# The last expert of a mixture block on Trainium2: token tiles normed earlier, the last product by column halves, the expert rows' chain in halves

## The chip, the cores and the metric

The program runs on one core of a Trainium2 chip. The metric is the device time of one execution in microseconds (us); less is better. A core has five engines that run their own instruction streams and meet at semaphores: PE (TensorE, matrix products), DVE (VectorE), ACT (ScalarE), POOL (GpSimd) and SP (SyncE), which here only issues transfers.

## What is computed

The block ends with a mixture of 16 experts and a norm over all 1024 tokens. Only this end is touched:

```
def expert_choice_ffn(h, router_w, w_gate, w_up, w_down):
    ...
    gates, idx = lax.top_k(jnp.swapaxes(aff, 1, 2), cap)
    xg = jax.vmap(lambda hb, ib: hb[ib])(h, idx)
    def expert(args):
        xe, wg, wu, wd = args
        return (jax.nn.silu(xe @ wg) * (xe @ wu)) @ wd
    ye = lax.map(expert, (jnp.swapaxes(xg, 0, 1), w_gate, w_up, w_down))
    ye = jnp.swapaxes(ye, 0, 1) * gates[..., None].astype(h.dtype)
    return jax.vmap(lambda ib, yb: jnp.zeros((n, dm), yb.dtype).at[ib.reshape(-1)].add(yb.reshape(-1, dm)))(idx, ye)
...
    x = x + g2[:, None] * expert_choice_ffn(h2, router_w[l], ...)
    return rmsnorm(x, final_g)
```

Each expert takes 128 of the 1024 tokens (1024 columns each), multiplies them with two weights of 1024 x 2816 and one of 2816 x 1024, and adds its rows to the stream. The last step divides every row by its root mean square and multiplies it with final_g.

## The kernel before, in words

Five stages follow one another; the last, `experts`, takes two thirds of the time. It goes over the experts e = 0 to 15, the first 15 in a loop, the last one (LAST) written out. The weights of one expert are cut into 18 units (n = 0 to 17). Units 0 to 3 hold gate and up columns 0 to 767, units 4 to 11 the other gate and up columns in three chunks, units 12 to 17 (DOWN = 12) the down weight; unit 17 is half as long as the units before it. All units from 4 to 16 hold 2 MB.

Every unit takes the same way. SP loads it into one of six buffers `w_raw` (lines 2139 and 2150), once PE has multiplied the unit six places earlier (`used`). ACT copies it rounded into one of three buffers `w_high` (line 2361) once PE is through with the unit three places earlier; DVE subtracts to get `w_low` (line 2426); PE multiplies tokens and weights in three products, high by high, high by low and low by high (lines 2311 to 2340). A unit of 2 MB has 24 matmuls of 512 columns. Between the units ACT applies silu and evicts, DVE multiplies gate and up, and PE turns the result (`transpose_act`, line 2296) for the down units; ACT and DVE split that too, into `a_high` and `a_low` (lines 2401 and 2476). Each engine does all of this in the order in which the code lists it: in step n, ACT makes the high part of unit n + 2 and DVE the low part of unit n + 1.

After the products DVE scales the expert's 128 rows (line 2483) and POOL adds them to the stream `scratch_moe` with an indirect transfer (line 2265), which signals `put`. In the last expert that is done otherwise. The stream without it is loaded in eight tiles of 128 tokens (`tile_load`, line 2219), each tile is squared and summed by ACT (`square`, line 2371), the root is taken by DVE and ACT together (`mean_of`, `root`), and the tile is multiplied with the inverse root and final_g: by DVE for tiles 0 to 4 and 7 (`normed`, line 2440), by ACT and POOL for tiles 5 and 6 (lines 2411 and 2274). SP stores the tiles (line 2222). POOL meanwhile fetches the 128 rows of the last expert from the stream (line 2271); DVE adds the products to them (line 2487), ACT squares and DVE norms them, and POOL writes them over their places in `out` (line 2277) after all eight stores have landed. The block ends with an all-engine barrier (line 2207), then a reset of the semaphores and one more barrier (lines 187 and 188).

In SP's queue the tiles 0 to 2 come just ahead of unit 17's load, tile 3 after the last gate-up product, tiles 4 to 7 after unit 12 is multiplied. ACT squares tiles 0 and 1 ahead of the high part of unit 16, tiles 2 and 3 ahead of that of unit 17, the others after the last high part.

Of the kernel before, what the change touches and what calls it, by code (L numbers as in the profile page):

```python
# [11 lines left out]
ALU = mybir.AluOpType  # L12
ACT = mybir.ActivationFunctionType
AX = mybir.AxisListType

P = 128
D = 1024
# [14 lines left out]
EPS = 1e-6  # L32
NE, FF, CAP = 16, 2816, 128
# [2119 lines left out]
def experts(k):  # L2153
# [32 lines left out]
    tile_at = (144, 148, 152, 182, 0, 4, 8, 12)  # L2186
    tile = [k.at(first, 4) for first in tile_at]
    tile_in = [k.sem(f"z_tile{m}") for m in range(8)]
    rows = k.at(178, 4)
    squares = ps[:, 4:6, :].rearrange("p b n -> p (b n)")  # L2190
    rows_in, ss, mean, rt, recip, scaled, by_dve, by_pool, stored, rows_done, rows_out, own = (
        k.sem("z_" + n) for n in ("rows_in", "ss", "mean", "sqrt", "recip", "scaled", "dve", "pool", "stored", "rows", "out", "own"))

    def experts_of(eng, body):

# [4 lines left out]
    def multiplied(e, n):  # L2200

        return e * UNITS + n + 1 + NS
# [1 line left out]
    def which(e):  # L2204
        return bass.ds(e, 1)

    with nc.Block() as block:
        @block.sync
        def _(sp):
            def loads(e, first):  # L2210
                for n in range(first, UNITS):
                    sp.wait_ge(used, multiplied(e, n - NS))
                    wt.load(sp, e, n)
            loads(0, NS)
            with sp.Fori(1, LAST) as e:
                loads(e, 0)

            def tile_load(m):
                sp.dma_start(tile[m], k.moe[m * P:(m + 1) * P, :]).then_inc(tile_in[m], 16)

            def store(m):
                sp.dma_start(k.out[0, m * P:(m + 1) * P, :], tile[m]).then_inc(stored, 16)
# [12 lines left out]
            for m in range(4, 8):  # L2235
                tile_load(m)
            for m in range(5):
                sp.wait_ge(by_dve, m + 1)
                store(m)
            for m in (5, 6):  # L2240
                sp.wait_ge(by_pool, m - 4)
                store(m)
            sp.wait_ge(by_dve, 6)
            store(7)
            sp.wait_ge(stored, 128)

        @block.gpsimd
        def _(pool):
# [3 lines left out]
            def tokens(e, last):  # L2252
# [19 lines left out]
                for i, m in enumerate((5, 6)):  # L2272
                    pool.wait_ge(scaled, i + 1)
                    nc.gpsimd.tensor_tensor(tile[m], tile[m], k.bc[:, k.FG, :], ALU.mult).then_inc(by_pool, 1)
                pool.wait_ge(rows_done, 2)
                pool.wait_ge(stored, 128)
# [5 lines left out]
        def _(pe):  # L2282
# [16 lines left out]
            def products(e, last_e):  # L2299
                pe.wait_ge(xev, e + 1)  # L2300
                for n in range(UNITS):
# [27 lines left out]
                    else:  # L2329
                        d = wt.down_order[n - DOWN]  # L2330
                        pe.wait_ge(alo, e * NCW + d // 2 + 1)
                        if n == DOWN:
                            pe.wait_ge(yev, e + 1)
                        for i in range(tiles[d]):
# [21 lines left out]
        def _(act):  # L2356
# [9 lines left out]

            def square(m):
                act.wait_ge(tile_in[m], 16)
                if m:
                    act.wait_ge(ss, m)  # L2370
                nc.scalar.activation(squares, tile[m], ACT.Square, accum_out=k.rstd[:, m:m + 1]).then_inc(ss, 1)

            def root(first, last, n):
                act.wait_ge(mean, n)
                nc.scalar.activation(k.rstd[:, first:last], k.rstd[:, first:last], ACT.Sqrt).then_inc(rt, 1)

            def step(e, last_e):
                for n in range(UNITS):
                    if last_e and n == UNITS - 4:
                        act.wait_ge(alo, NE * NCW)  # L2380
                        square(0)
                        square(1)
                    if last_e and n == UNITS - 3:
                        square(2)
                        square(3)
                    if n == 4:
                        act.wait_ge(used, multiplied(e, 3))
                        nc.scalar.activation(sg[:, 0:768], gate(0), ACT.Silu).then_inc(silu, 1)
# [13 lines left out]
                    if n == XT_AT + 1 and not last_e:  # L2402
                        high_tokens(e + 1)
                if last_e:
                    root(0, 4, 1)
                    for m in range(4, 8):
                        square(m)
                    root(4, 8, 2)
                    act.wait_ge(recip, 1)
                    for m in (5, 6):  # L2410
                        nc.scalar.activation(tile[m], tile[m], ACT.Copy, scale=k.rstd[:, m:m + 1]).then_inc(scaled, 1)
                    act.wait_ge(rows_done, 1)
                    act.wait_ge(ss, 8)
                    nc.scalar.activation(squares, ye, ACT.Square, accum_out=k.rstd[:, 8:9]).then_inc(ss, 1)
                    root(8, 9, 3)

            act.sem_inc(hi_done, 2)
            high_tokens(0)
# [3 lines left out]
        def _(dve):  # L2422
# [8 lines left out]

            link = Links(dve, own)

            def mean_of(first, last, n):
                dve.wait_ge(ss, n)
                r = k.rstd[:, first:last]
                nc.vector.tensor_scalar(r, r, 1.0 / D, EPS, ALU.mult, ALU.add).then_inc(mean, 1)

            def normed(m):
                nc.vector.scalar_tensor_tensor(tile[m], tile[m], k.rstd[:, m:m + 1], k.bc[:, k.FG, :], ALU.mult, ALU.mult).then_inc(by_dve, 1)  # L2440

            def last_rows():
                dve.wait_ge(rt, 1)
                link(nc.vector.reciprocal(k.rstd[:, 0:4], k.rstd[:, 0:4]))
                for m in range(3):
                    dve.wait_ge(tile_in[m], 16)
                    normed(m)
                mean_of(4, 8, 8)
                dve.wait_ge(tile_in[3], 16)
                normed(3)  # L2450
                dve.wait_ge(rt, 2)
                nc.vector.reciprocal(k.rstd[:, 4:8], k.rstd[:, 4:8]).then_inc(recip, 1)
                dve.wait_ge(recip, 1)
                dve.wait_ge(tile_in[4], 16)
                normed(4)

            def step(e, last_e):
                for n in range(UNITS):
                    if last_e and n == UNITS - 2:
                        mean_of(0, 4, 4)  # L2460
# [16 lines left out]
                    if n == XT_AT + 1 and not last_e:  # L2477
                        low_tokens(e + 1)
                if last_e:
                    last_rows()  # L2480
                dve.wait_ge(used, multiplied(e, UNITS - 1))
                dve.wait_ge(idxr, 2 * e + 1)
                nc.vector.scalar_tensor_tensor(ye, ps[:, 6:8, :].rearrange("p b n -> p (b n)"), k.gate_t[:, which(e)], k.bc[:, k.G2, :], ALU.mult, ALU.mult).then_inc(yev, 1)  # L2483
                if last_e:
                    dve.wait_ge(yev, NE + 1)
                    dve.wait_ge(rows_in, 16)
                    nc.vector.tensor_tensor(ye, ye, rows, ALU.add).then_inc(rows_done, 1)  # L2487
                    dve.wait_ge(tile_in[7], 16)
                    normed(7)
                    mean_of(8, 9, 9)  # L2490
                    dve.wait_ge(rt, 3)
                    link(nc.vector.reciprocal(k.rstd[:, 8:9], k.rstd[:, 8:9]))
                    nc.vector.scalar_tensor_tensor(ye, ye, k.rstd[:, 8:9], k.bc[:, k.FG, :], ALU.mult, ALU.mult).then_inc(rows_done, 1)

            dve.sem_inc(yev, 1)
            low_part(0, 0)
# [47 lines left out]
```

## Time and profile before

| | us |
|---|---|
| median of 3 runs | 2382.81 (2382.73 to 2383.91) |
| the profiled execution's own time | 2382.54 |
| its span, first to last instruction | 2380.8 |
| PE busy in the span | 2263.1 (95%) |
| DVE busy | 1934.8 (81%) |
| ACT busy | 1364.3 (57%) |
| POOL busy | 318.7 (13%) |
| mean granted clock of PE | 0.978 |

All starts below are microseconds from the start of the span. The profiled execution takes 1.74 us more than its span and lies 0.27 us below the median. In row views, L2361 is line 2361 of the kernel before; PEld is PE's weight load; SPq and POOLq are the queues of SP and POOL, where issues, waits and drains stand. Granted clock 1.00 is 2.4 GHz, 0.50 is 1.2 GHz.

### The profile page before, as it was taken

To read this page: it belongs to the slowest core of one execution; us is meant where nothing else is said; L and a number is where in the kernel's file an instruction comes from. 1 tells how busy PE (TensorE), PEld (TensorE's weight loads), DVE (VectorE), ACT (ScalarE), POOL (GpSimd) and SP (SyncE) were. 2 spreads that over 40 slices of the span, in tenths; PEclk is the share of its full clock that TensorE was granted. 3 is DMA by queue.
4 is the path that set the end of the run, shared out by engine and by line. 5 is a ranking of instruction groups with operands and counts; after the bars stand their busy time and mean duration, and the time that the engine had idled before them with its cause. 6 is when DMAs were issued, how large, how long until landed. Compare 5 with 4: busy or idle time off the path is not lost.

```text
span 2380.8 us, 27682 instructions
## 1 busy us (share of the span) xinstructions
PE 2263.1 (95%) x10710; PEld 1756.0 (74%) x10710; DVE 1934.8 (81%) x1338; ACT 1364.3 (57%) x884; POOL 318.7 (13%) x190
## 2 busy tenths in 40 slices
PE   8998999999999559999999999999999999999997
PEld 2335778875658448888888888888888888888885
DVE  5867798857965678988888889888888898898887
ACT  3035222252242246777777767767777677687676
POOL 1636100000000000210211202202102012022011
PEclk9999999999999779999999999999999999999998
DMA  8667345466642558999999999999999999999997
GB/s 294 251 257 292 111 111 146 115 243 240 241 167 89 216 191 342 390 357 409 368 368 410 356 370 410 356 387 388 361 408 365 369 410 355 370 410 355 398 381 289
DMA packets 201521, 734.81 MB, mean 309 GB/s; under 512 B 15202, under 2 KB 61186, under 8 KB 181429
## 3 DMA queue, kind: packets, MB, share of 16 engines
q1 hardware_dynamic: 193054, 702.42, 76.4%
q0 software_dynamic: 5328, 21.50, 3.1%
q10 hardware_dynamic: 3080, 10.09, 1.2%
q8 instruction: 38, 0.62, 0.1%
q14 instruction: 21, 0.17, 0.0%
HBM read 686.79 MB, written 47.17 MB: 308 GB/s over the span
## 4 chain that ended last, share of the span: by engine, by line
PE 63%; DVE 0%; DMA 0%; issue 0%; POOL 0%; DVEq 0%; POOLq 0%
PE psum L2340 20%; PE psum L2326 10%; PE psum L2328 10%; PE psum L2327 10%; PE psum L2311 4%; PE psum L2312 4%; PE psum L2313 4%; PE psum L2296 2%; PE psum L2285 1%; DVE arena L2440 0%; DVE w_low L2426 0%; DMA out<-arena 0%; DVE arena L2487 0%; DVE arena L2483 0%; DVE x_low L2430 0%
## 5 line engine op out<-in xcount | busy, mean ns | idle before, releaser
L2426 DVE TENSOR_TENSOR w_low<-w_raw,w_high 128x4096 fp32r<-128x4096 f32 (+2 forms) x288 | 1164.3, 4065 | 73.2 <-ACT w_high L2361 66.7
L2361 ACT ACTIVATE w_high<-w_raw 128x4096 fp32r<-128x4096 f32 (+2 forms) x286 | 958.2, 3354 | 396.7 <-PE psum L2340 177.3
L2326 PE MATMUL psum<-w_high,x_high 128*128 128x512 f32 x1024 | 403.9, 394 | 0.1
L2328 PE MATMUL psum<-w_high,x_low 128*128 128x512 f32 x1024 | 399.3, 390 | 0.0
L2327 PE MATMUL psum<-w_low,x_high 128*128 128x512 f32 x1024 | 398.6, 389 | 0.0
L2326 PEld LDWEIGHTS psum<-w_high,x_high 128*128 128x128 f32 x1024 | 192.6, 188 | 44.1 <-DVE w_low L2426 5.6
L2328 PEld LDWEIGHTS psum<-w_high,x_low 128*128 128x128 f32 x1024 | 192.2, 188 | 41.0
L2327 PEld LDWEIGHTS psum<-w_low,x_high 128*128 128x128 f32 x1024 | 192.4, 188 | 38.7
L2340 PE MATMUL psum<-w_high,a_high 128*128 128x512 f32 x704 | 219.8, 393 | 0.0
L2340 PE MATMUL psum<-w_low,a_high 128*128 128x512 f32 x704 | 217.2, 390 | 0.0
L2340 PE MATMUL psum<-w_high,a_low 128*128 128x512 f32 x704 | 217.0, 389 | 0.0
L2264 POOL TENSOR_TENSOR arena<-arena 1x1 f32<-1x1 f32 x15 | 47.2, 3147 | 1102.6 <-DVE arena L2483 1102.6
L2311 PE MATMUL psum<-w_high,x_high 128*128 128x512 f32 x384 | 152.0, 396 | 2.6 <-DVE x_low L2430 2.6
L2340 PEld LDWEIGHTS psum<-w_high,a_low 128*128 128x128 f32 x704 | 132.1, 188 | 27.9
L2340 PEld LDWEIGHTS psum<-w_low,a_high 128*128 128x128 f32 x704 | 132.2, 188 | 27.9
L2312 PE MATMUL psum<-w_low,x_high 128*128 128x512 f32 x384 | 150.3, 391 | 0.0
L2313 PE MATMUL psum<-w_high,x_low 128*128 128x512 f32 x384 | 150.1, 391 | 0.0
L2340 PEld LDWEIGHTS psum<-w_high,a_high 128*128 128x128 f32 x704 | 130.1, 188 | 25.1
L2476 DVE TENSOR_TENSOR a_low<-psum,a_high 128x1024 fp32r<-128x1024 f32 (+1 forms) x48 | 54.5, 1136 | 72.2 <-ACT a_high L2401 72.2
L1128 PE MATMUL psum<-p_xhigh,p_whigh 128*128 128x512 f32 x256 | 101.9, 398 | 0.0
L1129 PE MATMUL psum<-p_xlow,p_whigh 128*128 128x512 f32 x256 | 99.8, 390 | 0.0
L1130 PE MATMUL psum<-p_xhigh,p_wlow 128*128 128x512 f32 x256 | 99.8, 390 | 0.0
(376 smaller groups left out, 3092.1 us busy)
## 6 DMA issues: line engine op xcount, KB each, us to landing
w_raw<-in_ex_w_down SPq DMA_DIRECT2D x80, 2048.0 KB, 13.1
w_raw<-in_ex_w_gate SPq DMA_DIRECT2D x64, 2048.0 KB, 13.7
w_raw<-in_ex_w_up SPq DMA_DIRECT2D x64, 2048.0 KB, 16.3
w_raw<-in_ex_w_gate SPq DMA_DIRECT2D x64, 768.0 KB, 4.5
w_raw<-in_ex_w_up SPq DMA_DIRECT2D x64, 768.0 KB, 5.9
arena<-in_mod_w SPq DMA_DIRECT2D x24, 1024.0 KB, 6.9
w_raw<-in_ex_w_down SPq DMA_DIRECT2D x16, 1024.0 KB, 9.6
scratch_spec<-arena SPq DMA_DIRECT2D x8, 1024.0 KB, 11.6
```

What stands on the lines that cost most here:

```text
L1128: nc.tensor.matmul(o, whigh[n % NW][:, kk], high[:, kk, t], start=kk == 0, stop=False)
L1129: nc.tensor.matmul(o, whigh[n % NW][:, kk], low[:, kk, t], start=False, stop=False)
L1130: last = nc.tensor.matmul(o, wlow[n % NW][:, kk], high[:, kk, t], start=False, stop=kk == KD - 1)
L2311: nc.tensor.matmul(o, xt_h[:, x], h[:, f], start=kk == 0, stop=False)
L2312: nc.tensor.matmul(o, xt_h[:, x], l[:, f], start=False, stop=False)
L2313: last = nc.tensor.matmul(o, xt_l[:, x], h[:, f], start=False, stop=kk == KD - 1)
L2326: nc.tensor.matmul(o, xt_h[:, x], h[:, f], start=kk == 0, stop=False)
L2327: nc.tensor.matmul(o, xt_h[:, x], l[:, f], start=False, stop=False)
L2328: last = nc.tensor.matmul(o, xt_l[:, x], h[:, f], start=False, stop=kk == KD - 1)
L2340: last = nc.tensor.matmul(ps[:, 6 + half, :], x[:, a], m[:, i * D + half * 512:i * D + (half + 1) * 512], start=begins and first, stop=end ...
L2361: nc.scalar.activation(high[n % NHI][:, 0:w], raw[n % NS][:, 0:w], ACT.Copy).then_inc(hi_done, 1)
L2426: nc.vector.tensor_tensor(low[n % NS][:, 0:w], raw[n % NS][:, 0:w], high[n % NHI][:, 0:w].bitcast(F32), ALU.subtract).then_inc(lo_done, 1)
```

## The change

It changes only what the last expert does with the tiles and its rows, and the block's end:

- Tiles 0 to 2 are loaded ahead of unit 8, after a wait for the `put` of expert 14; squared by ACT ahead of the high parts of units 9, 10 and 11; normed by DVE in steps 12 to 14; stored early (`early_out`).
- Tiles 3 and 4 are loaded ahead of unit 17 and squared ahead of the high part of unit 15; tiles 5 and 6 are squared ahead of that of unit 17; tile 7 after it. DVE norms all eight tiles; POOL and ACT none.
- The first three squares use the result banks of the down products as scratch, so PE waits for them at unit 12.
- PE multiplies unit 17 first for columns 0 to 511, then for columns 512 to 1023, and signals each half (`half_down`). DVE, ACT and the norm of the rows follow by halves.
- The tiles have other places in the on-chip memory.
- The block is opened with `no_gpsimd_drain=True`, which leaves out POOL's drain ahead of the barrier at its end.

The core of the diff:

```diff
-    with nc.Block() as block:
+    with nc.Block(no_gpsimd_drain=True) as block:
...
             for n in range(UNITS):
                 sp.wait_ge(used, multiplied(LAST, n - NS))
-                if n == UNITS - 1:
+                if n == 8:
                     sp.wait_ge(put, 16 * LAST)
                     sp.wait_ge(xtr, LAST + 1)
                     for m in range(3):
                         tile_load(m)
+                if n == UNITS - 1:
+                    for m in (3, 4):
+                        tile_load(m)
                 wt.load(sp, LAST, n)
             sp.wait_ge(amul, NE * NCW)
-            tile_load(3)
+            tile_load(5)
             sp.wait_ge(used, multiplied(LAST, DOWN))
-            for m in range(4, 8):
+            for m in (6, 7):
                 tile_load(m)
...
+                        if n == DOWN and last_e:
+                            pe.wait_ge(ss, 3)
+                        if n == UNITS - 1 and last_e:
+                            for half in range(2):
+                                for i in range(tiles[d]):
...
+                                    nc.tensor.matmul(o, at_h[:, a], h[:, w], start=False, stop=False)
+                                    nc.tensor.matmul(o, at_h[:, a], l[:, w], start=False, stop=False)
+                                    last = nc.tensor.matmul(o, at_l[:, a], h[:, w], start=False, stop=i == tiles[d] - 1)
+                                last.then_inc(half_down, 1)
+                            return
...
-                    if last_e and n == UNITS - 4:
-                        act.wait_ge(alo, NE * NCW)
-                        square(0)
-                        square(1)
-                    if last_e and n == UNITS - 3:
-                        square(2)
+                    if last_e and n in (7, 8, 9):
+                        square(n - 7)
+                    if last_e and n == 11:
+                        root(0, 3, 1)
+                    if last_e and n == 13:
                         square(3)
+                        square(4)
+                    if last_e and n == 14:
+                        root(3, 5, 2)
+                    if last_e and n == 15:
+                        square(5)
+                        square(6)
...
+                    if last_e and n in (12, 13, 14):
+                        normed(n - 12)
+                    if last_e and n == 14:
+                        mean_of(3, 5)
+                    if last_e and n == 15:
+                        inverted(3, 5, 2)
+                        normed(3)
```

How the order on two engines changes. First ACT in the last expert, from the high part of unit 14 (buffer w_raw_79) on; w_raw_80, 81 and 82 hold units 15, 16 and 17. Before:

```order
L2361 ACTIVATE w_high_76<-w_raw_79 128x4096
L2361 ACTIVATE w_high_74<-w_raw_80 128x4096
L2401 ACTIVATE a_high<-psum 128x1024
L2371 ACTIVATE psum,arena<-arena 128x1024 x2
L2361 ACTIVATE w_high_75<-w_raw_81 128x4096
```

And now:

```order
L2374 ACTIVATE w_high_76<-w_raw_79 128x4096
L2389 ACTIVATE psum,arena<-arena 128x1024 x2
L2374 ACTIVATE w_high_74<-w_raw_80 128x4096
L2424 ACTIVATE a_high<-psum 128x1024
L2393 ACTIVATE arena<-arena 128x2
L2374 ACTIVATE w_high_75<-w_raw_81 128x4096
```

The two squares (tiles 0 and 1 before, 3 and 4 now) have moved from ahead of unit 16 to ahead of unit 15, and ahead of the eviction a_high.

Second SP, whose rows are the transfers of the last expert in the order of issue; w_raw_79 appears for unit 8 and again for unit 14. Before:

```order
L2150 DMA w_raw_78<-in_ex_w_up 128x4x1024
L2150 DMA w_raw_79<-in_ex_w_gate 128x4x1024
L2150 DMA w_raw_80<-in_ex_w_gate 128x4x1024
L2150 DMA w_raw_81<-in_ex_w_up 128x4x1024
L2150 DMA w_raw_82<-in_ex_w_up 128x4x1024
```

And now:

```order
L2150 DMA w_raw_78<-in_ex_w_up 128x4x1024
L2221 DMA arena<-scratch_moe 128x1024 x2
L2221 DMA arena<-scratch_moe 128x2x512
L2150 DMA w_raw_79<-in_ex_w_gate 128x4x1024
L2150 DMA w_raw_80<-in_ex_w_gate 128x4x1024
L2150 DMA w_raw_81<-in_ex_w_up 128x4x1024
```

Three tile loads now stand between the loads of unit 7 and unit 8.

## Rows read from the trace of the kernel before

**Rows 1.** Chain of waits from 2355 on: start, us, what held the end.

```profile
2354.90 8.63 PE psum L2340 x38
2363.53 0.02 issue
2363.55 1.29 DVE arena L2483
...
2364.87 1.88 DVE arena L2487
2366.75 3.29 DVE arena L2440
...
2370.05 2.84 DMA out<-arena
...
2372.93 0.79 issue
```

**Rows 2.** Timeline of ACT: start, us, line, output<-input, [idle before <-what ended it].

```profile
2294.34 3.64 ACT L2361 ACTIVATE w_high<-w_raw 128x4096 fp32r<-128x4096 f32 x1 [3.32 <-DMA w_raw<-in_ex_w_up]
...
2338.12 3.63 ACT L2361 ACTIVATE w_high<-w_raw 128x4096 fp32r<-128x4096 f32 x1 [1.81 <-PE psum L2340]
2341.66 1.00 ACT L2401 ACTIVATE a_high<-psum 128x1024 fp32r<-128x1024 f32 x1
...
2356.90 1.03 ACT L2371 ACTIVATE psum<-arena 128x1024 f32<-128x1024 f32 x1
...
2358.14 1.03 ACT L2371 ACTIVATE psum<-arena 128x1024 f32<-128x1024 f32 x1
```

**Rows 3.** Timeline of SP's queue: issues of unit 8 and of tiles 0, 1.

```profile
2282.61 0.37 SPq L2150 DMA_DIRECT2D w_raw<-in_ex_w_gate  x1
...
2332.61 0.80 SPq L2219 DMA_DIRECT2D arena<-scratch_moe  x2
```

**Rows 4.** Transfers issued at 2327.17 (unit 16), 2332.61 (tile 0): KB, us to landing.

```profile
w_raw<-in_ex_w_down SPq DMA_DIRECT2D x1, 2048.0 KB, 12.1
...
arena<-scratch_moe SPq DMA_DIRECT2D x1, 512.0 KB, 7.9
```

**Rows 5.** Timeline of POOL: its first instruction after expert 14's rows have landed.

```profile
2290.85 0.18 POOL L2267 TENSOR_TENSOR arena<-arena 128x1 int32<-128x1 int32 x1 [7.96 <-DMA scratch_moe<-arena]
```

**Rows 6.** Timeline of DVE in the last expert and behind its products.

```profile
2290.80 0.95 DVE L2472 TENSOR_TENSOR arena<-arena,psum 128x768 f32<-128x768 f32 x1
...
2342.69 1.22 DVE L2476 TENSOR_TENSOR a_low<-psum,a_high 128x1024 fp32r<-128x1024 f32 x1 [1.90 <-ACT a_high L2401]
2343.84 4.42 DVE L2426 TENSOR_TENSOR w_low<-w_raw,w_high 128x4096 fp32r<-128x4096 f32 x1
...
2362.08 1.29 DVE L2440 SCALAR_TENSOR_TENSOR arena<-arena 128x1024 f32<-128x1024 f32 x1
...
2369.95 0.14 DVE L2437 TENSOR_SCALAR arena<-arena 128x1 f32<-128x1 f32 x1
...
2370.56 1.28 DVE L2493 SCALAR_TENSOR_TENSOR arena<-arena 128x1024 f32<-128x1024 f32 x1
```

**Rows 7.** Timeline of PE: first two matmuls of unit 15.

```profile
2349.75 0.62 PE L2340 MATMUL psum<-w_high,a_high 128*128 128x512 f32 x2
```

**Rows 8.** Windows behind the last matmul: width, PE busy, granted clock, DMA share, GB/s.

```profile
2367.00:2367.50 0.50, 0.00 (x0) 0.51 1.04 426
```

**Rows 9.** Timeline of PE where expert 0 starts: first and tenth matmul.

```profile
861.08 0.79 PE L2311 MATMUL psum<-w_high,x_high 128*128 128x512 f32 x1 [2.63 <-DVE x_low L2430]
...
865.08 0.44 PE L2311 MATMUL psum<-w_high,x_high 128*128 128x512 f32 x1
```

**Rows 10.** Lines 2207 and 187, POOL's queue: ns min/median/max, first to last start.

```profile
L2207 POOLq DRAIN  x1: 2675/2675/2675, 2377.3 to 2377.3; - x1
...
L187 POOLq DRAIN  x5: 88/111/158, 209.6 to 2380.1; - x5
```

**Rows 11.** POOL's last transfer, issued at 2373.73: us to landing.

```profile
out<-arena POOLq DMA_INDIRECT x1, 3.3
```

More of the change, by code:

```diff
@@ L2185, in experts @@
     LAST = NE - 1
-    tile_at = (144, 148, 152, 182, 0, 4, 8, 12)
-    tile = [k.at(first, 4) for first in tile_at]
+    split = k.at(182, 24).rearrange("p (h n) -> p h n", h=2)[:, :, 1024:1536]
+    halves = lambda ap: ap.rearrange("p (h n) -> p h n", h=2)
+    tile = [halves(k.at(144, 4)), halves(ye), split] + [halves(k.at(first, 4)) for first in (148, 152, 182, 0, 4)]
     tile_in = [k.sem(f"z_tile{m}") for m in range(8)]
     rows = k.at(178, 4)
-    squares = ps[:, 4:6, :].rearrange("p b n -> p (b n)")
-    rows_in, ss, mean, rt, recip, scaled, by_dve, by_pool, stored, rows_done, rows_out, own = (
-        k.sem("z_" + n) for n in ("rows_in", "ss", "mean", "sqrt", "recip", "scaled", "dve", "pool", "stored", "rows", "out", "own"))
+    FG = halves(k.bc[:, k.FG, :])
+    DP = 1.0 / D
+    rows_in, ss, mean, rt, by_dve, stored, rows_done, rows_out, own, half_down, premul, inverse, early_out = (
+        k.sem("z_" + n) for n in ("rows_in", "ss", "mean", "sqrt", "dve", "stored", "rows", "out", "own", "half", "premul", "inverse", "early"))
     def experts_of(eng, body):
@@ L2271, in tokens @@
                 pool.indirect_dma_start(rows, None, k.moe, bass.IndirectOffsetOnAxis(ap=k.idx_now, axis=0)).then_inc(rows_in, 16)
[L2272 to L2276, printed above, removed]
+                pool.wait_ge(early_out, 48)
+                pool.wait_ge(rows_done, 4)
+                pool.wait_ge(stored, 80)
                 pool.indirect_dma_start(k.out[0], bass.IndirectOffsetOnAxis(ap=k.idx_now, axis=0), ye, None).then_inc(rows_out, 16)
@@ L2368, in square, with root @@
                 act.wait_ge(tile_in[m], 16)
+                b = 6 if m < 3 else 0
+                if m < 3:
+                    act.wait_ge(yev, NE)
+                if m == 3:
+                    act.wait_ge(silu, NE * NCW)
                 if m:
                     act.wait_ge(ss, m)
-                nc.scalar.activation(squares, tile[m], ACT.Square, accum_out=k.rstd[:, m:m + 1]).then_inc(ss, 1)
-            def root(first, last, n):
+                nc.scalar.activation(ps[:, b:b + 2, :], tile[m], ACT.Square, accum_out=k.rstd[:, m:m + 1]).then_inc(ss, 1)
+            def root(first, last, n, scale=1.0):
                 act.wait_ge(mean, n)
-                nc.scalar.activation(k.rstd[:, first:last], k.rstd[:, first:last], ACT.Sqrt).then_inc(rt, 1)
+                nc.scalar.activation(k.rstd[:, first:last], k.rstd[:, first:last], ACT.Sqrt, scale=scale).then_inc(rt, 1)
             def step(e, last_e):
                 for n in range(UNITS):
-                    if last_e and n == UNITS - 4:
-                        act.wait_ge(alo, NE * NCW)
-                        square(0)
-                        square(1)
-                    if last_e and n == UNITS - 3:
-                        square(2)
-                        square(3)
+                    if last_e and n in (7, 8, 9):
[3 more added lines that the diff above has]
+                    if last_e and n == 13:
+                        square(3)
+                        square(4)
[4 more added lines that the diff above has]
+                        square(6)
                     if n == 4:
@@ L2404, in step @@
                 if last_e:
[L2405 to L2415, printed above, removed]
+                    square(7)
+                    root(5, 8, 3)
+                    for h in range(2):
+                        act.wait_ge(rows_done, h + 1)
+                        act.wait_ge(ss, 8 + h)
+                        nc.scalar.activation(ps[:, 4 + h, :], ye[:, 512 * h:512 * h + 512], ACT.Square, accum_out=k.rstd[:, 8 + h:9 + h]).then_inc(ss, 1)
+                    root(8, 9, 4, DP)
+                    act.wait_ge(premul, 1)
+                    act.wait_ge(inverse, 4)
+                    nc.scalar.activation(ye[:, 0:512], ye[:, 0:512], ACT.Copy, scale=k.rstd[:, 8:9]).then_inc(rows_done, 1)
             act.sem_inc(hi_done, 2)
@@ L2432, in _, with mean_of, inverted @@
             link = Links(dve, own)
-            def mean_of(first, last, n):
-                dve.wait_ge(ss, n)
+            def mean_of(first, last):
+                dve.wait_ge(ss, last)
                 r = k.rstd[:, first:last]
-                nc.vector.tensor_scalar(r, r, 1.0 / D, EPS, ALU.mult, ALU.add).then_inc(mean, 1)
+                nc.vector.tensor_scalar(r, r, DP, EPS, ALU.mult, ALU.add).then_inc(mean, 1)
+            def inverted(first, last, n):
+                dve.wait_ge(rt, n)
+                nc.vector.reciprocal(k.rstd[:, first:last], k.rstd[:, first:last]).then_inc(inverse, 1)
+                dve.wait_ge(inverse, n)
@@ L2439, in normed @@
             def normed(m):
-                nc.vector.scalar_tensor_tensor(tile[m], tile[m], k.rstd[:, m:m + 1], k.bc[:, k.FG, :], ALU.mult, ALU.mult).then_inc(by_dve, 1)
+                dve.wait_ge(tile_in[m], 16)
+                nc.vector.scalar_tensor_tensor(tile[m], tile[m], k.rstd[:, m:m + 1], FG, ALU.mult, ALU.mult).then_inc(by_dve, 1)
             def last_rows():
[L2443 to L2455, printed above, removed]
+                r = k.rstd[:, 8:9]
+                cols = [slice(512 * h, 512 * h + 512) for h in range(2)]
+                dve.wait_ge(idxr, 2 * LAST + 1)
@@ new lines, in last_rows @@
+                dve.wait_ge(early_out, 48)
+                for h in range(2):
+                    dve.wait_ge(half_down, h + 1)
+                    link(nc.vector.scalar_tensor_tensor(ye[:, cols[h]], ps[:, 6 + h, :], k.gate_t[:, LAST:NE], k.bc[:, k.G2, cols[h]], ALU.mult, ALU.mult))
+                    dve.wait_ge(rows_in, 16)
+                    nc.vector.tensor_tensor(ye[:, cols[h]], ye[:, cols[h]], rows[:, cols[h]], ALU.add).then_inc(rows_done, 1)
+                dve.wait_ge(ss, 9)
+                nc.vector.tensor_tensor(ye[:, cols[0]], ye[:, cols[0]], k.bc[:, k.FG, cols[0]], ALU.mult).then_inc(premul, 1)
@@ L2457, in step @@
+                dve.wait_ge(ss, 10)
+                nc.vector.tensor_scalar(r, r, k.rstd[:, 9:10], D * EPS, ALU.add, ALU.add).then_inc(mean, 1)
+                inverted(8, 9, 4)
+                nc.vector.scalar_tensor_tensor(ye[:, cols[1]], ye[:, cols[1]], r, k.bc[:, k.FG, cols[1]], ALU.mult, ALU.mult).then_inc(rows_done, 1)
             def step(e, last_e):
                 for n in range(UNITS):
-                    if last_e and n == UNITS - 2:
-                        mean_of(0, 4, 4)
+                    if last_e and n == 10:
+                        mean_of(0, 3)
+                    if last_e and n == 12:
+                        inverted(0, 3, 1)
+                    if last_e and n in (12, 13, 14):
[5 more added lines that the diff above has]
+                        normed(3)
@@ L2479, in step @@
                 if last_e:
+                    mean_of(5, 8)
+                    normed(4)
+                    inverted(5, 8, 3)
+                    for m in range(5, 8):
+                        normed(m)
                     last_rows()
+                    return
                 dve.wait_ge(used, multiplied(e, UNITS - 1))
```

30 lines of the change are left out of this document (10 added, 20 removed).

## The prediction

> **What bounds the kernel now.** I read the page's busy shares first: PE is busy 95% of the span, so until its last matmul the kernel runs at PE's pace, and behind it there is a tail. The chain of waits dates both [rows 1]: PE ends at 2354.90 + 8.63 = 2363.53, and the span ends at 2380.80. So the tail is **17.27**. In it stand one behind the other DVE's scaling of the rows (1.29), the add (1.88), the norm of tile 7 (3.29, which has nothing to do with the rows), that tile's store (2.84), POOL's start (0.79), the scatter of the rows and the block's end.
>
> Then I asked what is late inside the last expert. ACT's timeline shows it waiting for a landing, unit 7's, until 2294.34 [rows 2]. From there I follow the transfers: unit 16 was issued at 2327.17 and landed 12.1 later, at 2339.3 [rows 4]. Nine loads of 2 MB, units 8 to 16, thus land in 2339.3 - 2294.3 = 45.0, one every **5.0**. Tile 0, issued at 2332.61 [rows 3], landed 7.9 later, at 2340.5 [rows 4]: 1.2 behind unit 16 and a quarter of 5.0. The reader is to see a queue that is full and serves in the order of issue. PE needs 24 matmuls, 5.45, for a unit of 2 MB, so the loads have hardly a reserve.
>
> **The early tiles.** SP came to unit 8 at 2282.61 [rows 3]. It now waits there for `put`, which POOL saw at 2290.85 [rows 5]: 8.2 in which SP's whole queue stands. That alone costs nothing, as unit 7 was still being moved until 2294.3. But three tiles then go ahead of unit 8. By the rows each takes 1.25, so units 8 to 16 land 3 x 1.25 = 3.75 later, unit 16 at 2339.3 + 3.75 = 2343.05. ACT already waited for unit 7's landing, so PE will idle around units 8 and 9. I bound this between 0 and 3.75 and need not settle it, because a larger delay follows in which it disappears.
>
> The Trainium skill's DMA: Bandwidth & Descriptors, section Rules for kernel authors, advises to issue a transfer early and wait for it late, so that its fixed cost is hidden. By that rule the early tiles are free and the weights lose nothing; by the rows, a full queue, they cost 3.75. I take the rows.
>
> **Tiles 3 and 4.** They are issued once unit 11 is multiplied, behind unit 16 in the queue. So they land at 2343.05 + 1.25 = 2344.30 and 2345.55. ACT must square both before the high part of unit 15, and the order rows above show that a_high, root and the high part of unit 16 stand behind it. Before, ACT could begin unit 15's high part at 2338.12 [rows 2]. Now, step by step:
>
> - square 4 from 2345.55, at the spacing of two squares, 2358.14 - 2356.90 = 1.24 [rows 2]: 2346.8
> - high part of unit 15, 3.63 [rows 2]: 2350.45
> - a_high, 1.00 [rows 2]: 2351.45
> - a_low on DVE, 1.22 [rows 6]: 2352.7
> - norm of tile 2, 1.29, which the change puts ahead of low part 15, and a mean [rows 6], overlapping a little: 2354.0
> - low part of unit 15, 4.42 [rows 6]: **2358.4**.
>
> Unit 15 began at 2349.75 [rows 7]. It now begins **8.65** later. PE has units 13 and 14 to do meanwhile, and even when these come 3 late they end near 2352.8: PE then idles some 5.6. Low parts 16 and 17 follow in time or within 0.4.
>
> **The clock.** At the end of the trace PE's granted clock, 1.00 while it worked, is at 0.51 in the window from 2367.0, 3.5 after the last matmul [rows 8]. Where PE starts at the low level, 1.2 GHz, nine matmuls take 865.08 - 861.08 = 4.00 [rows 9]; at 5.45 for 24 they take 2.05. An idle of 5.6 should let the clock fall, and the restart then costs **1.95**; the low bound is 0. PE's last matmul: 2363.53 + 8.65 + 1.95 = 2374.13.
>
> **The tail.** DVE norms tiles 5 to 7 until 2371.8 (low part 17 at about 2366.5, then four norms of 1.29 and small ones), so it is free for the first half of the rows, which PE ends 1.36 (six matmuls) before its last. DVE's half operations: 0.95 at 768 columns, 1.22 at 1024 [rows 6], so 0.68 at 512 by the slope (bounds 0.61, half of 1.22, and 0.95). Counted from the last matmul: second half scaled and added, 1.51; ACT's square of it with its readout 0.77 (half of 1.03, plus the 0.2 that the spacing leaves), 2.35; scalar work up to the last multiply, 2370.56 - 2369.95 = 0.61 [rows 6], 2.96; the multiply, 3.64, with ACT's half beside it. The stores of tile 7 land before that, near 2374.7. POOL's start 0.8 [rows 1], landing 3.3 [rows 11]: 7.75. Before, the scatter landed at 2373.73 + 3.3 = 2377.03, 3.77 ahead of the end; of this POOL's drain is 2.675 [rows 10].
>
> Where the drain goes is unknown. Line 187 holds another POOL drain, 0.09 to 0.16 in five cases [rows 10], but always right behind the one that is now left out. If the wait belongs to POOL after its transfer, line 187's drain inherits it: saved 0. If not: saved 2.67. I take 0, as the instruction is of the same kind and nothing stands between. The tail is 7.75 + 3.77 = **11.5**, so 5.75 less than 17.27. Early stores, the extra semaphores and PE's wait for three squares (done some 15 ahead of unit 12) I cost at nothing: they lie beside the matmuls. Were that cover gone, early stores would only queue behind the tile loads. No table load is added; one moves from the tail to step 11.
>
> **Sum.** +8.65 + 1.95 - 5.75 = +4.85. On the profiled execution's 2382.54 that is **2387.4**. This execution lies 0.27 below the median of 2382.81; against that it is +4.6, 0.19%. About 0.2%, 4.77, is what a measurement of this kernel can tell from no change.
>
> **Rivals.**
>
> 1. The drain really goes: 2387.4 - 2.67 = 2384.7, no change that can be told. For it: line 187's drain never took over 0.16. Against: it never followed a transfer directly. Chance 0.2.
> 2. The tile loads ride beside the weights, so that no landing moves and tiles 3 and 4 are there when unit 15 needs them; it decides at about 2339, as in time for the high part of unit 15. Then PE ends at 2363.53 and only the tail counts: 2382.54 - 5.75 = 2376.8, faster by 0.25%. Against: tile 0 landed 1.2 behind unit 16, not ahead of it. Chance 0.07. It is what the skill's rule above would give here; the trace speaks against it.
> 3. Slower: POOL's fetch of the last expert's rows, half a MB like a tile, starts behind the last turn of the products and goes over POOL's own queue. If its bytes are moved beside tiles 3 and 4, that is before 2345.55, tile 4 lands up to 1.25 later, and with it unit 15: 2388.6, 0.24% slower. Chance 0.18.
>
> My forecast, tile 4 as the gate, the clock falling and the drain inherited, has 0.5; 0.05 is left for what I do not see. The forecast's own terms (half operations 0.61 to 0.95, four of them on the path; 1.95 or 0 for the clock) spread it from about 2385.2 to 2388.6, so some two fifths of it lie above 2387.6.
>
> **The numbers.** Slower by over 0.2%: two fifths of 0.5, most of rival 3 and a little of the rest, 0.37. Faster: rival 2, 0.07. Within: 0.56. The range takes in rival 1 with the low ends of the unknown costs, 2382.6, and rival 3 with the high ends, 2390.0; rival 2 is left out.
>
> **What would show it.** ACT idle until about 2344 ahead of the square of tile 3, released by a transfer from scratch_moe; PE idle some 5 to 6 ahead of unit 15, released by w_low; a granted clock of 0.5 behind that; PE's last matmul near 2374; a drain of about 2.7 on line 187; 11.5 from the last matmul to the end. If tiles 3 and 4 land by 2340, or PE idles under 2 there, the forecast is wrong in its main term. If line 187's drain stays at 0.1, it is rival 1. If POOL's rows land ahead of tile 4, rival 3.

## The result and the profile after

The change takes **2386.47** (12 runs, 2384.34 to 2388.71) against 2382.90 for the kernel before on the same chip (12 runs): ratio 1.0016, 95% interval 1.0009 to 1.0024. It is slower, by 0.16%, and inside the 0.2% that count as no change. The prediction, 2387.4, is 0.9 high.

The profiled execution has a span of 2387.0 and a mean granted clock of 0.976. Before the spans are compared, 2.8 has to be taken off: ACT waits for unit 7 until 2297.10 where it was 2294.34 [rows 2], and nothing that the change touches lies ahead of that. The kernel before with only the drain left out, one of the experiments below, has 2297.10 there too. The profiled execution is the longest of the twelve, 2.24 above their median, and that of the kernel before lies 0.36 below its own of 2382.90; together that is 2.6, about the 2.8. The profiles of the experiments differ there too, from 0.2 less to 4.2 more. So distances inside the last expert are compared, not starts.

ACT's timeline after (start, us, line, output<-input, [idle before <-what ended it]; high parts are L2374, squares L2389, a_high L2424):

```profile
2297.10 3.63 ACT L2374 ACTIVATE w_high<-w_raw 128x4096 fp32r<-128x4096 f32 x1 [3.25 <-DMA w_raw<-in_ex_w_up]
...
2306.44 3.63 ACT L2374 ACTIVATE w_high<-w_raw 128x4096 fp32r<-128x4096 f32 x1 [5.01 <-DMA w_raw<-in_ex_w_gate]
...
2347.72 1.03 ACT L2389 ACTIVATE psum<-arena 128x1024 f32<-128x1024 f32 x1 [4.71 <-DMA arena<-scratch_moe]
...
2350.05 3.61 ACT L2374 ACTIVATE w_high<-w_raw 128x4096 fp32r<-128x4096 f32 x1
2353.57 1.00 ACT L2424 ACTIVATE a_high<-psum 128x1024 fp32r<-128x1024 f32 x1
```

Unit 8 (second row) now lands 9.3 behind unit 7. Tile 3 keeps ACT idle for 4.7, and only behind both squares come unit 15's high part and a_high. DVE waits for that (first row), norms tile 2 (second), makes unit 15's low part (third), and much later is idle when PE ends the rows' first half (fourth):

```profile
2354.60 1.22 DVE L2515 TENSOR_TENSOR a_low<-psum,a_high 128x1024 fp32r<-128x1024 f32 x1 [5.40 <-ACT a_high L2424]
2355.74 1.27 DVE L2468 SCALAR_TENSOR_TENSOR arena<-arena 128x1024 f32<-128x1024 f32 x1
...
2357.00 4.42 DVE L2448 TENSOR_TENSOR w_low<-w_raw,w_high 128x4096 fp32r<-128x4096 f32 x1
...
2376.64 0.75 DVE L2477 SCALAR_TENSOR_TENSOR arena<-psum,arena 128x512 f32<-128x512 f32 x1 [2.22 <-PE psum L2344]
```

SP's queue, which answers to [rows 3]: tiles 0 to 2, units 8 and 9, and later tiles 3 and 4.

```profile
2293.33 1.40 SPq L2221 DMA_DIRECT2D arena<-scratch_moe  x3
2294.78 1.20 SPq L2150 DMA_DIRECT2D w_raw<-in_ex_w_gate  x2
...
2339.30 0.80 SPq L2221 DMA_DIRECT2D arena<-scratch_moe  x2
```

What PE waited for in the last expert (us in total, times, longest), unit 15 first, units 8 and 9 second:

```profile
PE psum L2353 <- DVE w_low L2448: 4.9, 1, 4.9
PE psum L2325 <- DVE w_low L2448: 2.0, 1, 2.0
```

The windows behind these two waits (width, busy time of PE, PEld, DVE, ACT and POOL, then the granted clock, DMA share, GB/s):

```profile
2315.00:2316.00 1.00, 1.00 (x5) 0.82 (x4) 0.44 (x1) 1.00 (x2) 0.00 (x0) 0.79 1.03 414
2316.00:2317.00 1.00, 1.00 (x4) 0.74 (x3) 1.00 (x1) 0.88 (x3) 0.00 (x0) 0.50 1.05 422
...
2359.00:2360.00 1.00, 0.00 (x0) 0.00 (x0) 1.00 (x1) 1.00 (x1) 0.00 (x0) 0.98 0.69 260
2360.00:2362.00 2.00, 0.52 (x1) 0.50 (x2) 1.96 (x3) 1.91 (x4) 0.00 (x0) 0.50 0.00 0
...
2366.00:2367.00 1.00, 1.00 (x4) 0.78 (x3) 1.00 (x1) 0.00 (x0) 0.00 (x0) 0.61 0.00 0
2367.00:2369.00 2.00, 2.00 (x10) 1.63 (x9) 2.00 (x2) 0.00 (x0) 0.00 (x0) 1.00 0.04 8
```

The clock fell to 1.2 GHz (0.50) within the wait of 4.9, and behind that of 2.0 as well, when PE had already begun again. The chain of waits, from the rows of expert 14 to the end (start, us, what held it):

```profile
2281.16 12.11 DMA scratch_moe<-arena
...
2294.78 11.64 DMA w_raw<-in_ex_w_gate
...
2339.67 9.30 DMA arena<-scratch_moe
...
2361.48 13.67 PE psum L2353 x48
...
2381.80 0.79 issue
2382.59 0.98 POOL out L2276
```

Tile 4's transfer holds the chain until 2348.97. On PE's own timeline the matmuls of unit 15 are back at their usual pace from 2366.76 on (first row), and the last matmul starts at 2377.48 (second row) and ends near 2377.86:

```profile
2366.76 0.65 PE L2353 MATMUL psum<-w_high,a_high 128*128 128x512 f32 x2
...
2377.48 0.39 PE L2344 MATMUL psum<-w_high,a_low 128*128 128x512 f32 x1
```

From 2377.86 it is 9.14 to the end, against 17.27 before. At the end POOL has a branch but no drain on the block's line (2209), and on line 187 only short drains (ns min/median/max, first to last start):

```profile
L2209 POOLq COMPARE_BRANCH  x1: 41/41/41, 2385.9 to 2385.9; - x1
...
L187 POOLq DRAIN  x5: 88/111/150, 209.9 to 2386.3; - x5
```

### The profile page after: what moved, and what is told of

Its sections match the earlier page's. It is cut to its first block, busy times and chain, and to the rows that moved or that the text cites. A ratio compares the mean times of both kernels' runs of the same rounds, so it can differ in the third digit from the quotient of the medians.

```text
span 2387.0 us, 27698 instructions
## 1 busy us (share of the span) xinstructions
PE 2271.8 (95%) x10710; PEld 1762.3 (74%) x10710; DVE 1935.1 (81%) x1345; ACT 1362.5 (57%) x886; POOL 313.9 (13%) x188
## 4 chain that ended last, share of the span: by engine, by line
PE 61%; DMA 1%; DVE 1%; ACT 1%; issue 0%; POOL 0%; SPq 0%; DVEq 0%; POOLq 0%; ACTq 0%
PE psum L2353 19%; PE psum L2325 10%; PE psum L2327 9%; PE psum L2326 9%; PE psum L2310 4%; PE psum L2311 3%; PE psum L2312 3%; PE psum L2295 2%; PE psum L2284 1%; DMA scratch_moe<-arena 1%; DVE w_low L2448 1%; DMA w_raw<-in_ex_w_gate 0%; ACT w_high L2374 0%; DMA arena<-scratch_moe 0%; POOL arena L2265 0%
## 5 line engine op out<-in xcount | busy, mean ns | idle before, releaser
L2374 ACT ACTIVATE w_high<-w_raw 128x4096 fp32r<-128x4096 f32 (+2 forms) x286 | 958.2, 3354 | 394.8 <-PE psum L2353 175.4
```

The lines of the kernel that those rows point to most:

```text
L2374: nc.scalar.activation(high[n % NHI][:, 0:w], raw[n % NS][:, 0:w], ACT.Copy).then_inc(hi_done, 1)
```

## The experiments

Each ran some ten times beside the kernel before; intervals are of the ratio to it. The experiments were run in three groups on different chips, in which the kernel before took 2382.96 (the first four), 2382.78 (the next three) and 2382.31 (the last two), so medians of different groups compare only to about 0.7. Line numbers differ from kernel to kernel.

**The drain alone, both ways.** First the change with the drain back:

```diff
-    with nc.Block(no_gpsimd_drain=True) as block:
+    with nc.Block() as block:
```

> The change with POOL's drain at the block's end put back. Theory (the drain waits for POOL's own work after an indirect transfer and no other drain inherits it): a drain of 2.6 to 2.8 us on the block's line, line 187's drain again near 0.1, and the time 2.7 above the changed kernel's 2386.5: 2389.2. Rival (the time saved at the end comes from the shorter chain of the rows, the drain would overlap with the other engines' way to the barrier): 2386.5, with under 0.5 between landing and barrier.

Measured 2389.56, ratio 1.0025 (1.0016 to 1.0035): 3.1 above the change's median, with intervals that overlap, so the trace has to tell. POOL's branch and drains on lines 2209 and 187:

```profile
L2209 POOLq COMPARE_BRANCH  x1: 41/41/41, 2384.8 to 2384.8; - x1
...
L2209 POOLq DRAIN  x1: 2675/2675/2675, 2384.9 to 2384.9; - x1
...
L187 POOLq DRAIN  x5: 88/114/158, 209.5 to 2387.8; - x5
```

The same 2675 ns as in [rows 10]. From POOL's last branch to the end it is 2388.5 - 2384.8 = 3.7, in the change 2387.0 - 2385.9 = 1.1. Then the kernel before without the drain:

```diff
-    with nc.Block() as block:
+    with nc.Block(no_gpsimd_drain=True) as block:
```

> The kernel before with nothing changed but the drain left out. Theory: 2.7 less than before's 2382.9, so 2380.2, and a tail of 14.6 from PE's last matmul instead of 17.3. Rival (line 187's drain inherits the wait when nothing else has changed): 2382.9.

Measured 2381.34, ratio 0.9992 (0.9983 to 1.0001). By time alone this is undecided: 1.6 less, and the interval reaches from 4 less to none. Its trace has no drain on the block's line, and on line 187:

```profile
L187 POOLq DRAIN  x5: 88/111/150, 209.0 to 2380.2; - x5
```

PE ends at 2366.3 and the span at 2380.9: a tail of 14.6 in place of 17.27, and from unit 7's high part (2297.10) to the end of the span 2.7 less than before. Both kernels say the same: line 187's drain inherits nothing, and 2.6 to 2.7 are saved.

**Tiles 3 and 4 squared one step later**, behind unit 15's high part; their mean and root move too:

```diff
-                    if last_e and n == 13:
+                    if last_e and n == 14:
                         square(3)
                         square(4)
-                    if last_e and n == 14:
+                    if last_e and n == 15:
                         root(3, 5, 2)
-                    if last_e and n == 15:
                         square(5)
```

> The change with one thing moved: tiles 3 and 4 are squared ahead of the high part of unit 16 instead of unit 15 (their root, inverse and the norm of tile 3 one step later with them). Theory (ACT's wait for tile 4 holds unit 15): PE's idle of 4.9 ahead of unit 15 and the low clock behind it go, PE ends about 8 earlier, the time is 2378 to 2379.5; the idle around units 8 and 9 stays. Rival (DVE is late by its norms ahead of the low parts, ACT's wait is only where it shows): the norms of tiles 0 to 2 stay where they are, so 3 or more of the idle stays and the time is above 2383.

Measured **2379.57**, ratio 0.9984 (0.9975 to 0.9993): 6.9 less than the change. The interval excludes 1, and so does the change's on the other side: one step's place turns the change from slightly slower into slightly faster, each by 0.16%. PE's only wait of over 1 us is the early one, and ACT squares tile 3 without waiting for it (third row):

```profile
PE psum L2325 <- DVE w_low L2447: 2.0, 1, 2.0
```

```profile
2343.58 3.64 ACT L2374 ACTIVATE w_high<-w_raw 128x4096 fp32r<-128x4096 f32 x1 [1.80 <-PE psum L2353]
2347.12 1.00 ACT L2423 ACTIVATE a_high<-psum 128x1024 fp32r<-128x1024 f32 x1
2348.03 1.01 ACT L2389 ACTIVATE psum<-arena 128x1024 f32<-128x1024 f32 x1
```

DVE's norm of tile 2 still stands ahead of unit 15's low part here, so it was not the gate. The early loads stay too, and their cost now shows. Unit 7's high part (first row) and PE's last matmul (second row) in this trace:

```profile
2295.81 3.63 ACT L2374 ACTIVATE w_high<-w_raw 128x4096 fp32r<-128x4096 f32 x1 [3.07 <-DMA w_raw<-in_ex_w_up]
...
2368.59 0.39 PE L2344 MATMUL psum<-w_high,a_low 128*128 128x512 f32 x1
```

From the one to the end of the other it is 73.2, in the change 80.8, and before 2363.53 - 2294.34 = 69.2. So the place of the squares cost PE 7.6, and 4.0 are left: 2.0 of idle, and behind it a granted clock of 0.50 from 2315 to 2318.

**The tile loads spread out**: one ahead of each of units 10, 12 and 16, two ahead of 17; squares and norms follow later, and PE no longer waits for three squares at unit 12.

```diff
-                if n == 8:
+                if n == 10:
                     sp.wait_ge(put, 16 * LAST)
                     sp.wait_ge(xtr, LAST + 1)
-                    for m in range(3):
-                        tile_load(m)
+                    tile_load(0)
+                if n == 12:
+                    tile_load(1)
+                if n == 16:
+                    tile_load(2)
...
-                    if last_e and n in (7, 8, 9):
-                        square(n - 7)
+                    if last_e and n in (11, 13, 14):
+                        square((11, 13, 14).index(n))
```

> The change with the tile loads spread over places where the weights have a reserve: tile 0 ahead of unit 10, tile 1 ahead of unit 12, tile 2 ahead of unit 16, 3 and 4 ahead of unit 17; squares ahead of the high parts of units 13, 15 and 16, the others behind the last; all tiles normed behind low part 16; no wait of PE for squares. Theory (a full queue: each tile ahead of a unit makes it 1.25 later, which hurts only where a unit has no reserve): no idle of PE of over 1 in the last expert, PE ends as in the kernel before, the tail stays at 9 to 11, and the time is 2377 to 2378.5, below e3's by 0.5 to 1. Rival (the idle around units 8 and 9 comes from the wait for put, which holds SP's queue, not from the tiles' bytes): put is waited for at unit 10 here, when it has long landed, so this run cannot exclude it by itself, but it would then show the same gain with no idle at units 10 to 16 though tiles go ahead of them.

Measured 2378.81, ratio 0.9977 (0.9968 to 0.9986). PE has no wait of 1 us in the last expert, and from unit 7's high part (2296.28) to its last matmul it is 69.2 again, as before the change: the 4.0 are gone. But now DVE is late, and the tail is 12.3 where 9 to 11 was expected. DVE runs with no gap over 0.3 from low part 17 through five norms to the rows, which PE has ended at 2365.06 + 0.39 = 2365.45:

```profile
2361.47 6.07 DVE L2464 SCALAR_TENSOR_TENSOR arena<-arena 128x1024 f32<-128x1024 f32 x5
2367.45 0.75 DVE L2473 SCALAR_TENSOR_TENSOR arena<-psum,arena 128x512 f32<-128x512 f32 x1
```

**The wait for `put` without its tiles.** In the chain after, expert 14's transfer stands ahead of unit 8, as if the wait for it were the cause. So: the kernel with spread loads, the wait again ahead of unit 8, no tile there.

```diff
+                if n == 8:
+                    sp.wait_ge(put, 16 * LAST)
+                    sp.wait_ge(xtr, LAST + 1)
                 if n == 10:
-                    sp.wait_ge(put, 16 * LAST)
-                    sp.wait_ge(xtr, LAST + 1)
                     tile_load(0)
```

> As e4_tiles_spread, but SP again waits for put ahead of unit 8, as in the change, while no tile is loaded there: SP's queue stands up to the landing of expert 14's rows, and only that. Theory (what the early tiles cost is their bytes in a full queue, 1.25 us each, and SP's standing costs nothing because unit 7 is still being moved): no other time than e4, 2378.8 within 0.7, and PE's idle times around units 8 and 9 stay under 1 us. Rival (the standing queue is what makes unit 8 late): the high part of unit 8 waits some 4 us more for its landing, PE idles about 2 us around units 8 and 9 as in the change, and the time is up to 2 us more, 2380 to 2381.

Measured 2378.36, ratio 0.9983 (0.9974 to 0.9992): as without it. SP issues unit 8 only at 2292.03, and ACT waits for it no longer than there (0.78, with the spread loads alone 0.79):

```profile
2292.03 0.92 SPq L2150 DMA_DIRECT2D w_raw<-in_ex_w_gate  x2
```

```profile
2300.95 3.64 ACT L2376 ACTIVATE w_high<-w_raw 128x4096 fp32r<-128x4096 f32 x1 [0.78 <-DMA w_raw<-in_ex_w_gate]
```

From unit 7's landing wait, which ends at 2295.84 in this trace, unit 8's high part starts 5.11 later; in the change it is 2306.44 - 2297.10 = 9.34. The 4.2 between them are three tiles' bytes (1.4 each), not the standing queue.

**The rows at full width**, unit 17 not by halves, all else as in the change:

```diff
-                            for half in range(2):
-                                for i in range(tiles[d]):
+                            for i in range(tiles[d]):
+                                for half in range(2):
...
-                for h in range(2):
-                    dve.wait_ge(half_down, h + 1)
...
+                dve.wait_ge(half_down, 1)
```

> The change, but unit 17 is multiplied with both column halves in turn as before and the rows' chain runs at full width (scale, add, square, last multiply on 1024 columns). Theory (the halves shorten the chain behind the last matmul): 0.02 + 1.32 + 1.2 + 1.2 + 0.1 + 0.7 + 1.28 = 5.8 us from PE's last matmul to the end of the last multiply, against 3.87 in the change's profile: 2.0 more, about 2388.4 where the change is at 2386.5. Rival (the stores of the tiles, not the rows, release the scatter): no change, 2386.5.

Measured 2387.86, ratio 1.0024 (1.0015 to 1.0033): 1.4 above the change, intervals overlapping. The chain behind the last matmul, which ends near 2377.2:

```profile
2377.33 1.29 DVE arena L2471
2378.65 1.24 DVE arena L2473
2379.91 1.16 ACT psum L2432 x2
...
2381.71 1.30 DVE arena L2477
```

5.8 to the end of the last multiply, as expected, against 3.9 in the change. In the trace the halves win 1.9.

**Tiles 5 and 6 normed by ACT and POOL again**, on the kernel with spread loads:

```diff
-                    for m in range(3, 8):
+                    for m in (3, 4, 7):
                         normed(m)
...
+                for i, m in enumerate((5, 6)):
+                    pool.wait_ge(scaled, i + 1)
+                    nc.gpsimd.tensor_tensor(tile[m], tile[m], FG, ALU.mult).then_inc(by_pool, 1)
```

> As e4_tiles_spread, in whose profile DVE comes to the rows only 2 to 3 us after PE, because five norms stand ahead of them. Here tiles 5 and 6 are normed as before the change, by ACT (times the inverse root) and POOL (times final_g). Theory 1 (DVE's norms gate the tail; POOL's work costs DVE nothing): two norms of 1.2 less ahead of the rows, 2376.5. Theory 2 (DVE is slowed while POOL multiplies, as its add took 1.88 and its norm 3.29 beside POOL in the profile of before, against 1.2 and 1.28 alone): 2.4 won and about as much lost, 2378 to 2379.5, and DVE's rows in the profile show operations of 1.9 to 3.3 us where POOL multiplies.

Measured 2379.52, ratio 0.9987 (0.9978 to 0.9996): nothing won, two norms fewer on DVE notwithstanding. POOL multiplies from 2360.53 to 2367.30, and DVE in that time:

```profile
2359.29 5.80 DVE L2473 SCALAR_TENSOR_TENSOR arena<-arena 128x1024 f32<-128x1024 f32 x3
2365.02 0.74 DVE L2482 SCALAR_TENSOR_TENSOR arena<-psum,arena 128x512 f32<-128x512 f32 x1
2365.79 2.05 DVE L2484 TENSOR_TENSOR arena<-arena 128x512 f32<-128x512 f32 x1
2367.76 0.74 DVE L2482 SCALAR_TENSOR_TENSOR arena<-psum,arena 128x512 f32<-128x512 f32 x1
2368.54 0.69 DVE L2484 TENSOR_TENSOR arena<-arena 128x512 f32<-128x512 f32 x1
```

Three norms take 5.80, where the five of the spread loads took 6.07, 1.21 each, and the first add takes 2.05, the next 0.69: 2.2 + 1.4 lost for 2.4 won. The read from PSUM between them, 0.74, is not stretched.

**PE kept busy in the gap.** The change, with 20 matmuls behind unit 14 whose result is not used:

```diff
                     last.then_inc(used, 1)
+                    if last_e and n == 14:
+                        for _ in range(20):
+                            nc.tensor.matmul(ps[:, 2, :], at_h[:, 0:P], at_h[:, 0:512], start=True, stop=True)
```

> The change, with 20 extra matmuls of 512 columns behind unit 14 on PE (a_high by a_high into a result bank that nothing reads then; 20 x 0.227 = 4.5 us), so that PE works through most of the 4.9 us in which it stands ahead of unit 15. They add work and compute nothing that is used. Theory (the granted clock falls because PE stands, and the low clock costs 2.6 us behind it: 16.38 from the start of unit 15 to the last matmul against 13.78 at the full clock): granted clock 1.00 from 2356 on, 13.8 from unit 15 to the last matmul, and the time 2.6 lower, 2383.9, although the landing of tile 4 still gates unit 15. Rival (the low clock there has another origin, or unit 15 and 16 are paced by DVE's low parts anyway): no change, 2386.5.

Measured 2385.38, ratio 1.0010 (1.0001 to 1.0019): 1.1 less than the change, too little for the intervals to part them. In the trace unit 15 starts behind the fill, at the full clock:

```profile
2357.91 4.70 PE L2358 MATMUL psum<-a_high 128*128 128x512 f32 x20
2363.12 0.72 PE L2353 MATMUL psum<-w_high,a_high 128*128 128x512 f32 x2 [0.52 <-DVE w_low L2451]
```

```profile
2362.00:2364.00 2.00, 1.48 (x7) 0.93 (x6) 1.96 (x3) 1.91 (x4) 0.00 (x0) 1.00 0.00 0
2364.00:2366.00 2.00, 2.00 (x11) 1.62 (x10) 2.00 (x2) 2.00 (x3) 0.00 (x0) 1.00 0.34 139
```

From unit 15's start to the end of the last matmul (2376.92 + 0.39) it is 14.2, in the change 16.4; 13.8 was expected. From unit 7's high part to the end of the span it is 2.0 less than in the change, where the expectation had 2.6. So PE's standing made the clock fall, and that cost 2.2; behind the early wait of 2.0, which was not filled, the clock still fell (0.69 from 2316 to 2320).

**One norm into a gap of DVE.** The kernel with spread loads, tile 0's root taken alone and its norm put ahead of the last a_low, where DVE had waited 1.5:

```diff
+                        if last_e and n == DOWN + 1:
+                            inverted(0, 1, 1)
+                            normed(0)
                         dve.wait_ge(ahi, e * NCW + c + 1)
```

> As e4_tiles_spread, with the root of tile 0 taken alone and its norm put into the gap of 1.5 us in which DVE waits for the last a_high; the table load of 1.28 us comes with it. Theory (in e4 DVE's work, and not PE, sets the tail: DVE is busy without a gap from 2355 to the last multiply): one norm of 1.2 less behind low part 16, PE not later, 2377.4 to 2377.9. Rival (the inserted root and norm push the high and low part of unit 15, and PE idles ahead of it): 2379 to 2380.

Measured **2376.56**, ratio 0.9975 (0.9965 to 0.9985), the lowest median of the study, a little below the 2377.4 to 2377.9 that was expected. By time it cannot be parted from the spread loads alone: the medians differ by 2.2, the ratios only by 0.0002, 0.5 us, and their interval (0.9968 to 0.9986) overlaps. DVE's norm fills the gap, and a_low waits 0.42 where it was 1.51:

```profile
2341.45 1.28 DVE L2466 SCALAR_TENSOR_TENSOR arena<-arena 128x1024 f32<-128x1024 f32 x1
2343.16 1.23 DVE L2513 TENSOR_TENSOR a_low<-psum,a_high 128x1024 fp32r<-128x1024 f32 x1 [0.42 <-ACT a_high L2422]
```

From PE's last matmul to the end of DVE's last multiply it is 6.2, where the spread loads alone have 7.1. So the trace shows 0.9 won, and the time does not contradict it.

## Why the prediction was right, and where it was not

It was right on where time is lost and on the sign. That its time is so near is partly luck: a saving of 2.67 that it put at 0 and three costs that it set too low, 1.25 together, partly cancel. Against the forecast of +4.85 on the span, the profile gives 2387.0 - 2380.8 - 2.8 = +3.4. Step by step:

- **Early tiles: right, a little short.** Unit 8 lands 4.2 later (forecast 3.75), which rules out rival 2, and PE idles 2.0, within the bounds of 0 to 3.75. In the change the larger delay behind it swallows that, as forecast. With tiles 3 and 4 squared a step later the early loads stay and the kernel is faster than before, so alone they do not make it slower; but they are not free, as PE ends 4.0 later there than with the loads spread out. The Trainium skill's DMA: Bandwidth & Descriptors, section Rules for kernel authors, says that a transfer's fixed setup cost is overlapped when it is issued early. The prediction stretched that to the time of the bytes, which the rule does not speak of; the 4.2 here are such bytes, and no run here shows the setup cost by itself.
- **Tiles 3 and 4: right.** Less the 2.8, unit 15 starts at 2358.7 (forecast 2358.4), PE idle 4.9 ahead of it (forecast some 5.6; units 13 and 14 end 4.1 late, not 3). The experiment with the squares a step later shows the gate: the two squares ahead of the high part.
- **Clock: right in kind, mis-sized.** The term of 1.95 was taken from [rows 9], where nine matmuls ran at the low level. Unit 15 to the last matmul takes 16.4 against 13.8 before, so 2.6: twelve matmuls took 5.28, from 2361.48 to 2366.76, where the full clock needs 2.7, half of 5.45. With the gap filled the stretch takes 14.2, so 2.2 of the 2.6 is shown to be the clock's. That the clock would fall at the early gap too was not foreseen; the larger delay covers it.
- **The drain: wrong.** The step that failed is "line 187's drain inherits it: saved 0". Line 187's drain takes at most 0.15, with and without the other, and the 2.67 are gone. "An instruction of the same kind" was the argument, against the row itself: five drains on that line had never taken over 0.16. That was rival 1's mechanism, with its 0.2.
- **Tail: right but for the drain.** 11.5 less 2.67 is 8.83; it is 9.14. Half operations of DVE take 0.75, 0.69 and 0.68 (taken: 0.68).
- **POOL's fetch of the rows, rival 3: not seen.** POOL issues it at 2345.95, and its landing comes 10.6 later, behind tile 4's. Tile 4 lands 0.6 later than forecast once the 2.8 are off, half of the 1.25 that the rival asks for. But unit 8 already landed 0.5 later than forecast, long before POOL's fetch, and tiles 3 and 4 end ACT's waits at 2347.72 and 2348.97, the forecast 1.25 apart. So at most 0.2 is left for the fetch; that was not tried.

In numbers: +0.3 (start of unit 15), +0.65 (clock), +0.3 (tail), -2.67 (drain) make -1.4, from +4.85 to +3.4.

So the change wins 8.1 behind the last matmul and loses 11.5 ahead of it. Of the 8.1, 2.7 are the drain, which the kernel before can leave out as well, and 1.9 the halves; the other 3.5 were not tried alone, and the norm and the store of tile 7, which stood in the rows' way before [rows 1], no longer do. The win is real: with the order mended the kernel is 0.16% to 0.25% faster than before instead of 0.16% slower. What makes the profiles differ by up to 4.2 where the last expert begins stays open.

## What to carry to other kernels

Where an engine works through a written order, a step that waits for a transfer delays everything listed behind it: put it behind the work that PE needs next, and reckon its landing from the queue's backlog, not from its issue. A wait that the chain names can be free; take away its bytes and its standing separately before blaming either. Work taken off the end moves the bound: after PE was on time, DVE's norms held the rows, and filling an earlier gap of DVE won 0.9 in the trace, while handing work to POOL won nothing.

## What was not expected of the hardware

- POOL's drain at the block's end took 2.675 in the kernel before and in the change with the drain put back, although the scatter had already signalled its landing; the next drain, on line 187, takes up to 0.158 behind it and up to 0.150 without it.
- The granted clock fell to 0.50 in the windows from 2316 to 2319, behind a PE wait of 2.0 that PE had begun at 1.00.
- While POOL multiplies 128 x 1024 tiles, DVE's operations with all inputs in the arena, the on-chip memory outside PSUM, stretch (an add from 0.69 to 2.05, three norms from 3.6 to 5.80), while one that reads PSUM takes its usual 0.74. Before the change it was the same: the add took 1.88 while POOL multiplied [rows 1], and 1.24 at the same width without POOL (the run with the rows at full width).
